# The even mixer's four index query tiles as three fp32r passes over the weighted input

### What does this kernel compute?

```python
h = h + 0.5 * swiglu(rms_norm_2(h, ffn1_norm[0]), ffn1_w_in[0], ffn1_w_out[0])
hn = rms_norm_2(h, mix_norm[0])             # x * rsqrt(mean(x*x) + eps) * gain
y = even_mixer(hn, ev_w_in, ...)

def even_mixer(h, w_in, ...):
    aq, ak, av, iq, ik, iw, bq, bk, bv, bg = split_cols(h @ w_in, EVEN_SIZES)
    # iq: 512 columns, the index queries of 8 heads of 64; ik: 64 columns; iw: 8
    logits = einsum('bqhd,bsd->bqhs', iq, ik)
    score = einsum('bqh,bqhs->bqs', iw, relu(logits))   # decides the top_k keys
    ...
```

### Which lines change?

The query product runs as three fp32r passes, on the gained input split in two, and the four query weight tiles split in two. The split is made in the feed-forward part before: in its output loop ScalarE rounds each gained tile into `Hhi` (`round_tile`) and VectorE writes its remainder (`rest_of_tile`) into `Qlo` (the place of `W0` and `W1`), in place of `hp_tile`. Ahead of output tile 6, ScalarE rounds three query weight tiles (`round_query`) into `own_hi`, `rope_hi` and the place of `W2`, and VectorE writes their remainders (`rest_query`); the fourth goes into `piece_hi[2]` after the last output tile, since that place is a part of `split`. For the last output tile the order on ScalarE is rounding, then square; VectorE writes each remainder ahead of `add_square`. In the mixer ScalarE's `round_piece(2)` moves behind the `Ehi` copies, and pieces 0 to 2 wait until the query tiles that used their places are done. VectorE's order in the mixer is the same but for `rest_query(3)` ahead of it. Chunk 0's slot comes free with the last query tile. Two load semaphores are merged with others.

```diff
+QUERIES = 4
-EVEN_FREE = ([None] + [used_even(...) for c in range(1, 11)]
+EVEN_FREE = ([("mx_used", DEPTH * len(PIECES1) + QUERIES)] + [used_even(...) for c in range(1, 11)]
...
+        def query_piece(j):
+            slot = even_base % 2
+            own, lo = (w[:, slot, 0:KD * 512].rearrange("p (k c) -> p k c", k=KD)[:, :, P * j:P * j + P] for w in (wa, wa_lo))
+            hi = (own_hi[:], rope_hi[:], W_r[:, 8:12, :].rearrange("p k t -> p (k t)")[:, 0:KD * P], piece_hi[2])[j]
+            return own, hi.rearrange("p (k c) -> p k c", k=KD), lo
+        first_query = DEPTH * len(PIECES1)
+        Qlo = W_r[:, 0:KD, :]
...
 # TensorE, even()
-                from_gained(use(0, base, KD, 512), [(P * i, P, i) for i in range(4)], TT, 6).then_inc(S.prod_done, 1)
+                take()
+                for j in range(QUERIES):
+                    _own, hi, lo = query_piece(j)
+                    pe.wait_ge(S.mx_hi, first_query + j + 1)
+                    for kt in range(KD):
+                        if j == 0:
+                            pe.wait_ge(S.h_ready, upto(S.h_ready))
+                        rounded(PS[:, j, 0:TT], hi[:, kt, :], Hhi[:, kt, 0:TT], Qlo[:, kt, :], kt == 0)
+                    pe.wait_ge(S.mx_lo, first_query + j + 1)
+                    for kt in range(KD):
+                        mm = remainder(PS[:, j, 0:TT], lo[:, kt, :], Hhi[:, kt, 0:TT], kt == KD - 1)
+                    mm.then_inc(S.mx_used, 1)
+                    if j == 0:
+                        input_norm(TT, 6)
 # ScalarE, finish() (the last output tile)
                 for m in tail:
+                    if kind == "even":
+                        act.wait_ge(S.x_tile, upto(S.x_tile, 0) + 1)
+                        round_tile(T, t0, m, gain)
                     square(T, t0, m)
...
+                if kind == "even":
+                    round_query(3)
...
+            def round_query(j):
+                own, hi, _lo = query_piece(j)
+                act.wait_ge(WA[even_base % 2], 16 * (even_base // 2 + 1))
+                act.copy(hi, own).then_inc(S.mx_hi, 1)
 # ScalarE, even()
                     if n >= 3:
                         name, count = used_even(n - 3)
                         act.wait_ge(FREES[name], count)
+                    else:
+                        act.wait_ge(S.mx_used, first_query + (1, 2, 4)[n])
                     act.copy(piece_hi[n % 3], wa[:, c % 2, cols:cols + KD * P]).then_inc(S.ev_hi, 1)
...
-                for n in range(3):
+                for n in range(2):
                     round_piece(n)
                 product(base)
                 for part in range(2):
-                    act.wait_ge(S.h_ready, DEPTH * H_PARTS + KD + 1 + part)
+                    act.wait_ge(S.h_ready, DEPTH * H_PARTS + 2 * KD + 1 + part)
                     act.copy(Ehi[:, 4 * part:4 * part + 4, :], H[:, 4 * part:4 * part + 4, :]).then_inc(S.ev_xhi, 1)
+                round_piece(2)
                 act.wait_ge(S.ik_done, 1)
 # ScalarE, ffn(), ahead of output tile 6
+                    elif nxt and nxt[2] == "even":
+                        for j in range(3):
+                            round_query(j)
                     if nxt:
                         square(nxt[0], nxt[1], m)
-                    if nxt and nxt[2] in ("plain", "odd"):
+                    if nxt and nxt[2] in ("plain", "odd", "even"):
                         round_tile(nxt[0], nxt[1], m, nxt[3])
 # VectorE
+            def rest_query(j):
+                own, hi, lo = query_piece(j)
+                dve.wait_ge(S.mx_hi, first_query + j + 1)
+                dve.tensor_tensor(out=lo, in0=own, in1=hi.bitcast(F32), op=ALU.subtract).then_inc(S.mx_lo, 1)
...
             def even():
+                rest_query(3)
                 input_norm(TT, 0, "mix2g0")
...
+                    elif m == KD - 2 and nxt and nxt[2] == "even":
+                        for j in range(3):
+                            rest_query(j)
...
+                    if nxt and nxt[2] == "even":
+                        rest_of_tile(m, nxt[0], 0, nxt[1], lo=Qlo)
                     if nxt:
                         add_square(nxt[0])
-                    if nxt and nxt[2]:
+                    if nxt and nxt[2] and nxt[2] != "even":
                         rest_of_tile(m, nxt[0], 0, nxt[1])
...
-            ffn(TT, 0, None, 0.5, (TT, "mix2g0", False))
+            ffn(TT, 0, None, 0.5, (TT, "mix2g0", "even"))
```

More of the change, by code:

```diff
@@ L71 @@
 SIGNALS = '''
-    con_in con1_in gain_in w_half xw1_in x23_in w2_in par_in x_in meta_in mask_in wm_in0 wm_in1 out_written wa0 wa1 w_hi w_lo head_hi head_lo
+    con_in con1_in gain_in w_half xw1_in x23_in w2_in par_in x_in meta_in mask_in wm_in out_written wa0 wa1 w_hi w_lo head_hi head_lo
     dve_chain act_chain rope_ang rope_ready
@@ L83 @@
     ik_done iq_ready ix_logit ix_relu ix_acc ix_ready iw_in iw_ready picked_ready
-    rt_s rt_m rt_pv vt_ready vt_turned dx_out sm_even pool_y mx_xhi mx_xlo mx_hi mx_lo mx_used ev_hi ev_lo ev_rest ev_xhi ev_xlo ev_used dv_turn fill_in ring0 ring1 ret_ready dv_in dv_out out_in pm_in pool_out od_hi od_lo od_whi od_wlo od_used'''
+    rt_s rt_m rt_pv vt_ready vt_turned dx_out sm_even pool_y mx_xhi mx_xlo mx_hi mx_lo mx_used ev_hi ev_lo ev_rest ev_xhi ev_xlo ev_used dv_turn fill_in ring0 ring1 ret_ready dv_in dv_out out_in pool_out od_hi od_lo od_whi od_wlo od_used'''
 Signals = namedtuple("Signals", SIGNALS)
@@ L201, in out_used @@
     return "ev_used", AHEAD_EVEN + (4 * part + m if part < 2 else 4 + m) + 1
-EVEN_FREE = ([None] + [used_even(max(n for n in range(PIECES_EVEN) if piece_even(n)[0] == c)) for c in range(1, 11)]
+EVEN_FREE = ([("mx_used", DEPTH * len(PIECES1) + QUERIES)] + [used_even(max(n for n in range(PIECES_EVEN) if piece_even(n)[0] == c)) for c in range(1, 11)]
              + [out_used(5, 2), rest_even(out_even(7, 2))])
@@ L679, in load_mla @@
                     sp.wait_ge(S.ffn_done, NSPLIT * l)
-                sp.dma_start(wm[:], wmla[l]).then_inc((S.wm_in0, S.wm_in1)[l], 16)
+                sp.dma_start(wm[:], wmla[l]).then_inc(S.wm_in, 16)
             first = wmix[0:P * MIX1[0]].rearrange("(p w) -> p w", p=P)
@@ L734, in _ @@
             pool_at = out_at + 2 * P * width
-            sp.dma_start(pool_w, wmix[pool_at:pool_at + P * 4 * P].rearrange("(p w) -> p w", p=P)).then_inc(S.pm_in, 16)
+            sp.dma_start(pool_w, wmix[pool_at:pool_at + P * 4 * P].rearrange("(p w) -> p w", p=P)).then_inc(S.out_in, 16)
             load_mix(len(MIX_ODD) - 3)
@@ L984, in mixer1 @@
                 pe.wait_ge(S.ml_done, upto(S.ml_done))
-                pe.wait_ge((S.wm_in0, S.wm_in1)[l], 16)
+                pe.wait_ge(S.wm_in, 16 * (l + 1))
                 for h in range(4):
@@ L1459, in odd @@
                 attend_transposes(swa[1], 2)
-                pe.wait_ge(S.pm_in, 16)
+                pe.wait_ge(S.out_in, 48)
                 pe.wait_ge(S.pool_y, upto(S.pool_y))
@@ L2192, in _ @@
                 ffn(SEQ, (SEQ, META, "mixer1", None) if l < DEPTH - 1 else (TT, 0, "plain", "ffn1g0"), f"fconv{l}")
-            ffn(TT, (TT, 0, "even", None))
+            ffn(TT, (TT, 0, "even", "mix2g0"))
             even()
```

### What did one profiled run look like?

One profiled execution on the slowest core, in us unless ns is written; L12 is line 12 of the kernel. 1 busy time (PEld: TensorE's weight loads), 2 busy tenths in 40 slices (PEclk: granted clock), 3 DMA queues, 4 the chain that ended last, 5 costly groups with the idle time before them and its releaser, 6 DMA issues.

```text
span 1746.9 us, 32968 instructions
## 1 busy us (share of the span) xinstructions
PE 1729.7 (99%) x13414; PEld 1662.6 (95%) x13414; DVE 1209.6 (69%) x1872; ACT 846.1 (48%) x1123; POOL 44.5 (3%) x32
## 2 busy tenths in 40 slices
PE   9999999999999999999999999999999999999999
PEld 7879999988899999999989889999999999899999
DVE  6968986477798856776468746777557665777763
ACT  5656554356565544334256565334443344564342
POOL 0001000000100000000043000000000000000000
PEclk9999999999999999999999999999999999999999
DMA  6233556433245554445333422545444453335553
GB/s 259 79 140 111 197 180 226 158 124 145 73 170 192 206 212 163 175 177 199 124 145 145 168 87 99 192 168 204 173 163 168 176 205 136 130 127 201 180 213 120
DMA packets 36635, 284.28 MB, mean 163 GB/s; under 512 B 5056, under 2 KB 7360, under 8 KB 9024
## 3 DMA queue, kind: packets, MB, share of 16 engines
q1 hardware_dynamic: 36544, 283.00, 44.2%
HBM read 281.93 MB, written 1.05 MB: 162 GB/s over the span
## 4 chain that ended last, share of the span: by engine, by line
PE 86%; DVE 8%; ACT 4%; DMA 1%; issue 1%; SPq 0%; ACTq 0%; DVEq 0%
PE PS L1476 25%; PE PS L1481 24%; PE PS L1477 24%; PE PS L935 3%; PE PS L770 1%; PE PS L814 1%; DMA wa<-in_wmix 1%; PE PS L1245 1%; PE PS L1144 0%; DVE split L2284 0%; PE PS L961 0%; PE PS L1418 0%; DVE hidlo L2312 0%; PE PS L1131 0%; ACT more L1673 0%
## 5 line engine op out<-in xcount | busy, mean ns | idle before, releaser
L1476 PE MATMUL PS<-Hhi,split 128*128 128x272 f32 (+1 forms) x2216 | 549.0, 286 | 1.8 <-DVE Hlo L2259 1.5
L1477 PE MATMUL PS<-Hlo,split 128*128 128x272 f32 (+1 forms) x2120 | 520.3, 284 | 0.0
L2284 DVE TENSOR_TENSOR split<-wa,split 128x2048 fp32r<-128x2048 f32 (+2 forms) x174 | 358.7, 2062 | 126.1 <-ACT split L1622 126.1
L1476 PEld LDWEIGHTS PS<-Hhi,split 128*128 128x128 f32 x2216 | 416.4, 188 | 4.0 <-issue 1.9
L1477 PEld LDWEIGHTS PS<-Hlo,split 128*128 128x128 f32 x2120 | 399.2, 188 | 0.3
L1622 ACT CAST split<-wa 128x2048 fp32r<-128x2048 f32 (+2 forms) x174 | 299.5, 1721 | 65.7 <-PE PS L1481 60.3
L1481 PE MATMUL PS<-Hhi,split 128*128 128x256 f32 (+1 forms) x2080 | 274.8, 285 | 0.0
L1476 PE MATMUL PS<-hidhi,split 128*128 128x256 f32 (+1 forms) x1088 | 269.0, 286 | 1.1 <-DVE hidlo L3013 0.9
L1477 PE MATMUL PS<-hidlo,split 128*128 128x256 f32 (+1 forms) x1088 | 267.6, 284 | 0.0
L1481 PEld LDWEIGHTS PS<-Hhi,split 128*128 128x128 f32 x2080 | 261.9, 188 | 0.0
L1476 PEld LDWEIGHTS PS<-hidhi,split 128*128 128x128 f32 x1088 | 205.0, 188 | 2.1 <-DVE hidlo L3013 1.3
(11 more groups left out here) (465 smaller groups left out, 2413.4 us busy)
## 6 DMA issues: line engine op xcount, KB each, us to landing
wa<-in_wfi SPq DMA_DIRECT2D x126, 1024.0 KB, 4.8
wa<-in_wfo SPq DMA_DIRECT2D x48, 1408.0 KB, 5.9
wa<-in_wmix SPq DMA_DIRECT2D x24, 2048.0 KB, 7.7
wa<-in_wmix SPq DMA_DIRECT2D x4, 1536.0 KB, 6.4
wa<-in_wmix SPq DMA_DIRECT2D x4, 1024.0 KB, 6.6
H<-in_wfi SPq DMA_DIRECT2D x3, 1024.0 KB, 10.6
G<-in_wfi SPq DMA_DIRECT2D x3, 1024.0 KB, 4.9
wa<-in_wmix SPq DMA_DIRECT2D x1, 1824.0 KB, 7.5
```

Source lines behind the costliest of these rows:

```text
L1476: pe.matmul(o, hi, xhi, start=first, stop=False)
L1477: pe.matmul(o, hi, xlo, start=False, stop=False)
L2284: dve.tensor_tensor(out=wlo[n % 2][:, at:width], in0=wa[:, c % 2, at:width], in1=whi[n % 2][:, at:width].bitcast(F32), op=ALU.subtract).th ...
```

### What were the times without the change?

| | |
|---|---|
| median of 3 runs | 1749.37 us (1748.26 to 1751.37) |
| the profiled execution | 1748.69 us |
| its span, first to last instruction | 1746.9 us |
| mean granted TensorE clock | 0.999 |

### What was expected?

TensorE, busy 99% of the span, was taken as the bound. 1748.69 - 2.58 + 0.18 + 3.38 (idle and restart) = 1749.67 us for the profiled execution, 1750.4 for the median of new runs; range 1747.5 to 1753.0.

### Faster or slower?

The edit hardly moved the run time (+0.14%).

The changed kernel took 1752.72 us (median of 20 runs, 1748.91 to 1755.01), the kernel before 1749.44 (20 runs, 1748.16 to 1751.37): ratio 1.0014, interval [1.0008, 1.002], so by the ratio 2.5 us slower (1.4 to 3.5); the two medians lie 3.3 us apart. The change is real and small; it is inside the 0.2% that the prediction took as its bound for "the same", and inside its range, but above its time of 1750.4.

A forecast was written before the change was run, and what follows sets the result against it.

The forecast's parts named there:

- TensorE's own work: Index query tiles at the even mixer's start: 32 fp32 matmuls (14.67 us) become 96 fp32r (12.09 us), gain 2.58 us.
- The stall of the last input tile: In the query tiles, the 15th fp32r matmul waits for VectorE's last remainder: 0.18 us, bounds 0 and 0.4.
- Work moved into the feed-forward part: ScalarE's roundings and VectorE's remainders lie under TensorE's output tiles: costed at nothing, with 3.7 us to spare.
- The new wait: Before the first split tile, `IQ` and `Elo` stand behind a late third remainder: mixer 0.98 us later, TensorE idle 3.1 us.
- The clock: Behind the new 3.1 us gap, TensorE's granted clock may fall to 0.50, costing 1.3 to 1.7 us; kept as a rival.
- The forecast proper: Even mixer 0.98 us later, carried to the end, clock at 1.00 behind the gap: 1750.4 us, chance 0.52.
- rival 1: The gap before the split tile costs the clock too: +0.98 + 1.5 = +2.5 us, 1751.9; chance 0.32.
- the gap of 1.73 us: Before 40.28 in the profiled trace, TensorE idles 1.73 us and the clock stays at 1.00; cited against a fall.
- What follows the stage: Behind the split tile's start the order is as before and TensorE sets the pace: 0.98 us carried to the end.
- Rivals 2 and 4: 2: VectorE not held up, gain stays, 1747.0 (0.07). 4: early feed-forward split passes 859.2, +3 us, 1752.4 (0.03).
- Rival 3: Slower by over 0.2%: low clock behind the gap outlasts one spell; from +3.5 us, e.g. +6, 1755.4; chance 0.06.

The follow-up runs named there:

- the change once more: The changed kernel as it is, run again for a second trace of its clock, against the kernel before: 1753.00 us, ratio 1.0019.
- the first experiment: The changed kernel with VectorE's third remainder moved behind `IQ` and `Elo`: 1745.93 us, ratio 0.9979 to the kernel before.
- the second experiment: The changed kernel with six extra fp32 matmuls between the index key tile and the wait, waits untouched: 1749.11 us, ratio 1.0002 to the kernel before.
- the third experiment: The changed kernel with ScalarE's third rounding ahead of the two `Ehi` copies, VectorE's order kept: 1749.60 us, ratio 0.9999 to the kernel before.

### Why was the prediction right, and where it was not?

**TensorE's own work: right.** 96 fp32r matmuls at 0.126, the sums and a stall of 0.18 us gave 12.73 us; measured 12.74. The stall of the last input tile is there (0.34 - 0.12 = 0.22 us).

**Work moved into the feed-forward part: right** at nothing. That part took 192.85 us in both.

**The new wait: right.** 0.98 us forecast for the first split matmul; 1.01 in the trace of the change, 1.00 with the gap filled. Its place, its cause (VectorE's order) and the idle time (3.1 forecast, 3.17 measured) were as written; removing the cause removed it.

**The clock: the step that failed.** The forecast proper, at 0.52, had the clock hold over the gap, so it ended at +0.98; rival 1, at 0.32, had the spell, at +2.5 and 1751.9. The runs showed rival 1, and its price: 1.52 us in the first trace for a forecast of 1.3 to 1.7. Its sum of 2.5 us is what the ratio of 1.0014 gives; the medians, 3.3 us apart, give more, and the change once more has 3.3 by its ratio (1.75 to 4.9). The row that spoke against it, the gap of 1.73 us that cost nothing, was weighed too high: it is one execution of a place that goes either way. All eight traces have that gap, of 1.67 to 2.47 us; a spell follows in two of them, behind 1.67 and 1.88, and none behind 2.47. So a gap's length alone does not settle it at that size. Rival 1's price was too low as an upper bound: in the second trace the spell lasted 6.8 us and the shift was 3.50. By the Trainium skill ("TensorE: Matmul & The Clock Gate", section "Why this matters for your kernels"), which warns of idle gaps between matmul bursts, the fall was to be expected; all three traces of the 3.17 us gap agree.

**What follows the stage: not all of it.** The prediction carried its 0.98 to the end at no further cost, and named as a sign of being wrong that work behind 900 moves by something else than the one shift. Up to VectorE's last addition it moves by the shift alone, within 0.08 us. The last store does not: in both traces of the change it lands 1.4 to 1.5 us later than in the others, a term that the sum had at nothing, and its cause stays open. The range held because it was drawn to include rival 1; that it had room for this term as well is luck.

**Rivals 2 and 4: out.** The gain did not stay, and no late split was seen: TensorE's only stall ahead of the key tile is that of the last input tile. Rival 2's gain of 2.40 us is what the first experiment got in the stage (2.44), by moving the remainder behind which `IQ` and `Elo` had stood. **Rival 3** has its mechanism in the second trace (a spell that goes on), at 3.50 us beside the 3.5 that the prediction named as its point. Which of the two lengths is the usual one stays open with two traces.

### What carries over to other kernels?

When a buffer is given a second use, follow every in-order queue in which its refill stands: here the wait cost nothing where it was added (ScalarE), and 3.4 us two engines further, because VectorE's next instruction in order was not the one that TensorE needed next. Put the work that the critical engine waits for ahead of work that is due later; two lines of order turned a loss of 2.5 us into a gain. And price an idle gap of TensorE with the clock: here a gap of 3.17 us cost 1.5 to 2.5 us more behind it.

### What did the runs show of the hardware?

A spell at the lower clock in one place of an unchanged part of the program decides part of the spread between the traces. Six of the eight traces have a spell near 1520, and from the eight matmuls to VectorE's last addition they take 846.92 to 847.00 us; the traces of the first and the second experiment have none, and take 845.89 and 845.87. That is 1.06 us for the same code with the same work, behind a gap of 1.38 to 1.40 us that all eight have. Two traces (the change's first, and the third experiment) also have a spell near 41, and these came to the mixer at 860.58 and 860.30 us, the other six at 858.18 to 859.30. Whether filling these gaps, as the second experiment did at the split tile, would keep such places steady was not tried.
